# Expert rows and activations turned by VectorE in 32x32 blocks instead of by TensorE and ScalarE

## The diff under test

VectorE now turns both operands itself. Its transpose works on 32x32 blocks, so that a 128-row turn is made of parts of 32 partitions, each written to the quarter of the partitions to which its features belong. TensorE's three groups of turns and ScalarE's copies of them to SBUF go. The rows of the next expert are turned by VectorE after the last activation of an expert, when the gather has landed. The third round is one sequence again, and rows 64 to 127 of act_t[1] need no zeros any more.

```diff
 (scalar)
-            def hTe_out(n):
-                act.wait_ge(S["xt_ready"], n)
-                act.activation(hTe.rearrange("p (a k) s -> p a (k s)", a=2), PS[:, 5:7, 0:4 * CAP], ACT.Copy).then_inc(S["hTe_ready"], 1)
-
-            tA = bank(7).rearrange("p (k s) -> p k s", k=4)
...
-                        act.wait_ge(S["turned"], ne * 2 + 1)
-                        act.activation(actT[:, 0:4, :], tA[:, :, 0:CAP], ACT.Copy)
-                        act.activation(actT[:, 4:8, 64:CAP], tA[:, :, CAP:SLOTS], ACT.Copy).then_inc(S["actT_ready"], 1)
...
-                        act.wait_ge(S["turned"], ne * 2 + 2)
-                        act.activation(actT[:, 4:8, 0:64], tA[:, :, 0:64], ACT.Copy).then_inc(S["actT_ready"], 1)
-                        hTe_out(b * SELS + e + 2)
 (tensor)
-            def turn_rows(n, half, u):
-                pe.wait_ge(gath[u], half * 16)
-                for k in range(KD):
-                    mm = pe.transpose(bank(5 + k // 4, CAP, CAP * (k % 4)), xg[u][0:CAP, P * k:P * k + P], ident[0:CAP, 0:CAP])
-                mm.then_inc(S["xt_ready"], 1)
...
-                        rest = ((1, 0), (1, 1), (3, 0), (3, 1))
-                        gu_round(bank(2), rest, range(6))
-                        pe.wait_ge(S["act_full"], ne * 2 + 1)
-                        for k in range(4):
-                            mm = pe.transpose(bank(7, P, P * k), act_t[0][:, P * k:P * k + P], ident)
-                        mm.then_inc(S["turned"], 1)
-                        gu_round(bank(2), rest, range(6, KD))
+                        gu_round(bank(2), ((1, 0), (1, 1), (3, 0), (3, 1)))
...
-                        pe.wait_ge(S["act_full"], ne * 2 + 2)
-                        for k in range(4):
-                            mm = pe.transpose(bank(7, P, P * k), act_t[1][:, P * k:P * k + P], ident)
-                        mm.then_inc(S["turned"], 1)
-                        if u == 0:
-                            turn_rows(b * SELS + e + 2, b * (NE // 2) + i + 1, 1)
-                        else:
-                            turn_rows(b * SELS + e + 2, b * (NE // 2 + 1) + i + 2, 0)
 (vector)
+            def turn_rows(u):
+                rows = xg[u].rearrange("p (k x) -> p k x", k=KD)
+                for g in range(CAP // GRP):
+                    for q in range(4):
+                        ins = dve.transpose(hTe[32 * q:32 * q + 32, :, GRP * g:GRP * g + GRP],
+                                            rows[GRP * g:GRP * g + GRP, :, 32 * q:32 * q + 32])
+                ins.then_inc(S["hTe_ready"], 1)
+
+            def turn_act(half, parts):
+                a = act_t[half].rearrange("p (k x) -> p k x", k=4)
+                for j, (g, k) in enumerate(parts):
+                    for q in range(4):
+                        ins = dve.transpose(actT[32 * q:32 * q + 32, k:k + 4, GRP * g:GRP * g + GRP],
+                                            a[GRP * j:GRP * j + GRP, :, 32 * q:32 * q + 32])
+                ins.then_inc(S["actT_ready"], 1)
...
+                        dve.wait_ge(S["act_full"], ne * 2 + 1)
+                        dve.sem_inc(S["turn_may"], 1)
+                        turn_act(0, ((0, 0), (1, 0), (2, 0), (2, 4)))
...
+                        dve.wait_ge(S["act_full"], ne * 2 + 2)
+                        dve.sem_inc(S["turn_may"], 1)
+                        turn_act(1, ((0, 4), (1, 4)))
+                        if u == 0:
+                            dve.wait_ge(gath[1], (b * (NE // 2) + i + 1) * 16)
+                        else:
+                            dve.wait_ge(gath[0], (b * (NE // 2 + 1) + i + 2) * 16)
+                        dve.sem_inc(S["turn_may"], 1)
+                        turn_rows(1 - u)
```

More of the change, by code:

```diff
@@ L283, in build_step @@
         relu_done round_done router_ready row_ms rsumT_ready rsum_set s_ready sel_ready sidx_taken sig_done
-        slot5_set slot_ready slots_moved small_in smask_done sq_done stT_in strip_in sums_ready turned
+        slot5_set slot_ready slots_moved small_in smask_done sq_done stT_in strip_in sums_ready turn_may
         unused_done up_full vnew_in vtail_out wblk_done wcol_in wiT_in wi_out wo0_in wo1_in wv_in xg_done
-        xn_in xt_ready y_ready zero_rows zi_set zq_done zq_zero ztmp_in""".split()
+        xn_in y_ready zero_rows zi_set zq_done zq_zero ztmp_in""".split()
         S = {n: sem(n) for n in names}
@@ L748, in _ @@
             act.activation(rt_w, rt_w, ACT.Exp).then_inc(S["sel_ready"], 1)
-            def hTe_out(n):
-                act.wait_ge(S["xt_ready"], n)
-                act.activation(hTe.rearrange("p (a k) s -> p a (k s)", a=2), PS[:, 5:7, 0:4 * CAP], ACT.Copy).then_inc(S["hTe_ready"], 1)
-            tA = bank(7).rearrange("p (k s) -> p k s", k=4)
             def experts(b):
-                hTe_out(b * SELS + 1)
                 with act.Fori(0, NE // 2) as i:
@@ L1168, in experts @@
                 pick(b * SELS + 1, 0, 0)
-                turn_rows(b * SELS + 1, b * (NE // 2 + 1) + 1, 0)
                 pe.wait_ge(S["gT_done"], 1)
@@ L1452, in _ @@
             L(dve.tensor_copy(gT[0:NE, 4, :], bank(5, P)[0:NE]))
-            L(dve.memset(b_rows, 0.0))
-            dve.memset(act_t[1][64:P], 0.0).then_inc(S["gT_done"], 1)
+            dve.memset(b_rows, 0.0).then_inc(S["gT_done"], 1)
             def compare(e, u):
@@ L1474, in experts @@
                 index(b * SELS + 1, 0)
+                dve.wait_ge(gath[0], (b * (NE // 2 + 1) + 1) * 16)
+                dve.sem_inc(S["turn_may"], 1)
+                turn_rows(0)
                 with dve.Fori(0, NE // 2) as i:
```

## The program it belongs to

```python
def moe_ffn(h, w_router, b_router, w_gu, b_gu, w_down, b_down):
    x = h.reshape(-1, D_MODEL)                       # 536 tokens x 1024
    logits = (x @ w_router).astype(jnp.float32) + b_router
    top_v, top_e = lax.top_k(logits, TOP_EXPERTS)    # 4 of 32
    gates = jax.nn.softmax(top_v, axis=-1)
    ...
    def expert_block(args):
        xe, e = args
        gu = xe @ w_gu[e] + b_gu[e]                  # 1024 -> 2048
        gate = jnp.minimum(gu[:, :D_EXPERT], SWIGLU_LIMIT)
        up = jnp.clip(gu[:, D_EXPERT:], -SWIGLU_LIMIT, SWIGLU_LIMIT)
        act = (up + 1.0) * gate * jax.nn.sigmoid(SWIGLU_ALPHA * gate)
        return act @ w_down[e] + b_down[e]           # 1024 -> 1024
    ...
    y = jnp.zeros((N + 1, D_MODEL), jnp.float32).at[slot_tok].add(yb * slot_gate[:, None])[:N]
```

## Where the time went without the edit

| what | before |
|---|---|
| time, median of 3 runs | 1703.83 us (1700.35 to 1703.93) |
| the profiled execution's own time | 1704.17 us |
| its span in the trace | 1702.7 us |
| TensorE matmul busy | 1641.1 us (96%) |
| VectorE busy | 619.3 us (36%) |
| ScalarE busy | 307.7 us (18%) |
| moved by DMA | 510.61 MB, mean 300 GB/s |

### Profiler output for the unedited kernel

The page is one execution under the profiler, slowest core; times in us unless marked ns, Lnnn a source line. Parts: engine busy times, 40 slices in busy tenths (PEclk is TensorE's granted clock), DMA queues, the critical chain, the costliest instruction groups (busy, mean ns, idle before and its releaser), DMA issues. The chain is left out here.

```text
span 1702.7 us, 33604 instructions
## 1 busy us (share of the span) xinstructions
PE 1641.1 (96%) x13843; PEld 773.1 (45%) x13843; DVE 619.3 (36%) x1187; ACT 307.7 (18%) x618; POOL 213.8 (13%) x276
## 2 busy tenths in 40 slices
PE   7999999999999499999999999999999999999995
PEld 6578577776665333333333333333333333333332
DVE  3409937902422523333323332333233333323333
ACT  1400021004501111111121112111111111111112
POOL 3612500004400000000000000000000000000000
PEclk9999999996999599999999999999999999999996
DMA  4543754723081389999999999999999999999963
GB/s 164 183 155 120 254 207 148 241 88 118 8 324 74 126 325 400 392 404 393 390 404 397 398 388 401 391 398 390 399 392 393 395 400 395 383 401 394 395 253 114
DMA packets 70606, 510.61 MB, mean 300 GB/s; under 512 B 11266, under 2 KB 11714, under 8 KB 45330
## 3 DMA queue, kind: packets, MB, share of 16 engines
q1 hardware_dynamic: 60170, 485.61, 72.0%
q0 software_dynamic: 10384, 24.33, 6.0%
HBM read 491.74 MB, written 22.57 MB: 302 GB/s over the span
## 5 line engine op out<-in xcount | busy, mean ns | idle before, releaser
L1150 PE MATMUL PS<-weight_ring,region_experts 128*32 128x512 f32 x6144 | 680.1, 594 | 4.1 <-issue 2.9
L1150 PEld LDWEIGHTS PS<-weight_ring,region_experts 128*32 128x32 f32 x6144 | 198.8, 110 | 416.1 <-issue 413.2
L816 PE MATMUL PS<-region_x,region_w 128*128 128x268 f32 x1056 | 246.3, 393 | 2.0 <-ACT region_x L647 1.1
L1157 PE MATMUL PS<-weight_ring,act_turned 128*32 128x512 f32 x2048 | 232.2, 594 | 0.0
L816 PEld LDWEIGHTS PS<-region_x,region_w 128*128 128x128 f32 x1056 | 201.1, 192 | 44.2 <-issue 3.5
L1456 DVE TENSOR_TENSOR region_experts<-region_experts,region_x 128x640 bf16<-128x640 f32 x33 | 27.2, 826 | 402.3 <-DMA region_experts<-b_gu 402.0
L601 POOL DMA_INDIRECT y_acc<-region_x,idx_i x32 | 46.2, 1445 | 642.1 <-issue 642.1
L1157 PEld LDWEIGHTS PS<-weight_ring,act_turned 128*32 128x32 f32 x2048 | 63.3, 110 | 137.7 <-issue 134.0
L1163 PE MATMUL PS<-weight_ring,act_turned 128*32 128x256 f32 x2048 | 122.2, 379 | 0.0
L1163 PEld LDWEIGHTS PS<-weight_ring,act_turned 128*32 128x32 f32 x2048 | 66.6, 110 | 71.3 <-issue 38.3
L585 POOL DMA_INDIRECT region_x<-h_rows,idx_i x33 | 33.5, 1015 | 441.6 <-DVE idx_i L1470 428.5
(11 more groups left out here) (254 smaller groups left out, 1286.0 us busy)
## 6 DMA issues: line engine op xcount, KB each, us to landing
weight_ring<-w_gu SPq DMA_DIRECT2D x128, 2048.0 KB, 14.0
weight_ring<-w_down SPq DMA_DIRECT2D x64, 2048.0 KB, 16.6
region_w<-w_mt SPq DMA_DIRECT2D x33, 512.0 KB, 4.2
weight_ring<-cache_kT SPq DMA_DIRECT2D x64, 256.0 KB, 4.0
weight_ring<-cache_v SPq DMA_DIRECT2D x64, 256.0 KB, 3.9
weight_ring<-w_out SPq DMA_DIRECT2D x2, 2048.0 KB, 10.9
weight_ring<-bias_strip SPq DMA_DIRECT2D x1, 2560.0 KB, 12.1
region_x<-xT SPq DMA_DIRECT2D x4, 536.0 KB, 7.2
```

The lines of the kernel that those rows point to most:

```text
L816: mm = pe.matmul(PB[j % 2][0:rows, a, 0:HALF], lhs(k), rhs(k)[:, HALF * a:HALF * a + HALF], start=(k == 0), stop=(k == nk - 1))
L1150: mm = pe.matmul(out[GRP * j:GRP * j + GRP], hTe[:, k, GRP * g:GRP * g + GRP], weights(c)[:, k, :], start=(k == 0), stop=(k == KD - 1))
L1157: pe.matmul(bank(3)[GRP * j:GRP * j + GRP], actT[:, k, GRP * g:GRP * g + GRP], w_dn[:, k, 512 * q:512 * q + 512], start=(k == 0), stop=(k ...
```

## Forecast, written ahead of the run

The prediction took TensorE and the weight transfers as both full in the expert stage. TensorE would save up to 32 us, the transfers give back all but 3 us: 1701 us, range 1676 to 1716.

## On the chip

Run time went up by 0.66%.

| what | before | after |
|---|---|---|
| time, median | 1703.88 us (4 runs, 1700.35 to 1706.07) | 1715.03 us (4 runs, 1712.67 to 1716.64) |
| ratio to before, 95% interval | | 1.0066 (1.0045 to 1.0087) |
| the profiled execution's own time | 1704.17 us | 1714.73 us |
| its span | 1702.7 us | 1713.2 us |
| first expert's first round ends at | 599.04 us | 599.73 us |

The change makes the kernel 0.66% slower, 11 us. The end of an expert's first round is read from the five small matmuls that make the row indices and stand directly behind that round. Of the 10.5 us between the two spans, 1050.68 - 1041.14 = 9.5 us come out of the 31 periods, 0.3 us from each.

What follows compares the result with a forecast made beforehand.

Steps and rivals of the forecast that it cites:

- TensorE saves up to about 1 us per expert, since the turns by VectorE end before TensorE needs them: Expert stage: VectorE's last turns end before today's matmuls do, saving TensorE up to about 1 us per expert, 32 us.
- The transfers give back nearly all: Expert stage: TensorE then waits longer for weights, whose bytes are unchanged, leaving 3 us gained of 32 us.
- VectorE has the room: VectorE, busy 309 of 1000 us, can take the added turns, 7.8 us per expert, or 11.4 us with fixed cost.
- The rival that the forecast named: VectorE's 4-byte turns cost twice the shuffle's rate; rows end 2 us late per expert, about 1765 us; slower 0.23.

## Review

### Why the prediction was wrong

**The main cause.** TensorE gave up its turns and then waited for VectorE's turns for longer than its own had lasted. Without turns and without waits TensorE needs 31.27 us for an expert (the first period, from one expert's first round to the next one's, of the kernel with all turns left out), and with its own turns 33.38 us, so the turns that went gave back 2.11 us. The changed kernel's period is 33.89 us, so 2.62 us were lost again: 1.87 us in two recorded waits for turned activations, 0.13 us before the first round, behind the turned rows, and, by difference, 0.62 us in the starts after these stops. The kernel before had also lost 0.21 us per expert (33.59 - 33.38), which went when its weights' bytes were halved, and the changed kernel does not lose it: it is slower by 2.62 - 2.11 - 0.21 = 0.30 us. So the period went from 33.59 to 33.89 us, 9.5 us in 31 periods.

How much of this is the transfers' doing was measured by halving the bytes of the weights: then the changed kernel takes 1700.55 us and the kernel before 1698.31 us, so that the change costs 2.2 us and not 11. The difference shows in one place. With all bytes a scatter takes 10.5 us to land; VectorE must see it before it makes the next indices, and the 16 turns of the first half end late, for a wait of 0.86 us (59.9 us less 32 times 1.01, over 32). With half the bytes it lands in 5.4 us, and the wait is 0.41 us. 0.45 us in 31 periods are 14 us, and 1715.03 - 1700.55 = 14.5 us is what the changed kernel loses to the full weight traffic. The kernel before loses 4.5 us to it.

Two steps of the forecast failed, and either of them alone turns its gain of 3 us into a loss. With the transfers out of the way VectorE's turns still cost more than they give (the 2.2 us above). With VectorE's turns left out altogether the transfers still give back more than all: 1712.2 us, against 1702.6 us for the kernel before beside it. The stated range, 1676 to 1716 us, reaches to the measured 1715.03 us by its width and not by its reasons: its only way to a slower kernel was another one.

**"TensorE saves up to about 1 us per expert, since the turns by VectorE end before TensorE needs them": wrong, the first step that failed.** The forecast put a turn of 128 columns at 0.16 us, or 0.26 us with a fixed cost of 0.1 us, and one of 256 at up to 0.43 us. Measured are 0.302 and 0.435 us. 16 turns take 5.05 us and 8 take 2.51 us. Beyond that, the forecast looked only at the turns after the last activation. It left out the 16 turns ahead of the first down half, which stand in a chain scatter, indices, up half, product, turns, and are the last to arrive there. It also compared the end of the eight turns with the moment at which TensorE started the second half in the kernel before, with its own turns still ahead of it. TensorE, rid of them, now stands there sooner: the chain ends about when it used to, and the second half is 1.01 us late in every expert, where the forecast had it 0.5 to 1.3 us earlier than before. With the transfers out of the way the change saves nothing: 33.45 us per expert against 33.38 us.

**"The transfers give back nearly all": right that they are the next limit, wrong that they only take back the gain; the second step that failed.** In the kernel before the first eleven periods are 33.38 us to the hundredth, which is TensorE's own pace, and the last twenty 33.70 us in the mean. With half the bytes all periods are 33.38 us and the kernel is 4.5 us faster than the kernel before on the same chip. So TensorE's pace and the transfers' pace lay 0.3 us apart. The forecast took the transfers' time for an expert as given, 33.5 us, however TensorE asks for it. It is not. With all turns left out, TensorE needs 31.3 us in the one period that holds no wait, and the kernel still takes 1712.2 us, its last twenty periods at 34.0 us. With half of the activations' turns left out it is 1711.5 us, with the scatter's wait taken out of VectorE's chain 1711.6 us, and in both waits for weights came (63.4 and 13.9 us) where waits for VectorE had gone. Over stretches of 200 us the transfers delivered 394 to 397 GB/s in the kernel before; in these three it was 395 to 399 GB/s in the first stretch and then 386 to 393 GB/s, while TensorE waited for weights. In the two kernels with turns left out the granted clock also fell now and then after TensorE's long waits; in the one without the scatter's wait it was full, and its last twenty periods took 34.01 us.

**"VectorE has the room": right, and beside the point.** It is busy 679 of 1000 us after the change. What counts is when the turns end, not what share of the time they fill. With all 36 turns made beside the work, so that nothing waits for them, the kernel takes 1710.6 us, and without any 1712.2 us: the turns' mere presence costs nothing that can be measured.

**The rival that the forecast named** was a 4-byte turn at half the shuffle's rate, for 1765 us. It did not come: the shuffle moves a column in 1.27 ns (1.95 us for 1536), and from 128 to 256 columns a turn takes 0.133 us more, 1.04 ns per column. What the forecast had too small is the fixed part, 0.302 - 0.133 = 0.169 us, paid 36 times per expert, 6.1 us. The Trainium skill (Vector Engine (DVE) Microarchitecture Reference, "5.2 Measured stream behaviour on trn2") has, for built-in operations with one or two sources, 1.0417 ns per column and about 75 ns for each instruction; this trace agrees on the first figure for turns and measures 169 ns in the place of the second.

**Which part costs.** With activations alone turned by VectorE, and rows by TensorE as before, the kernel takes 1715.4 us, the whole loss. With rows alone turned by VectorE it takes 1706.0 us, 1.0022 of before (1.0006 to 1.0038): its 12 turns of 256 columns, 5.4 us, end 2.3 us before the next expert's first round starts (1429.83 against 1432.09 us in its timeline).

**What stays open.** Why the same bytes need about 34.0 us per expert when TensorE asks for them sooner, and 33.7 us in the kernel before. VectorE's turns are not the reason: without any turn the kernel takes 1712.2 us and with all turns made beside the work 1710.6 us. The clock is not the whole reason either, since 34.01 us were also measured at the full clock. The times at which requests for weights, gathers and scatters fall on the queue are a candidate, and no run here varied them by themselves. Nor was the order of the loads changed, and no kernel without turns ran at half the bytes, which would give the pace with both limits away.

### What to carry to other kernels

Before taking work off an engine that is busy throughout, measure the next limit by itself: here leaving the turned work out altogether would have shown that no gain was to be had (1712.2 us), and halving the bytes that the transfers' pace lay only 0.3 us above TensorE's. When a whole-width operation of one engine becomes many small ones of another, count the fixed cost of each (0.17 us here) along the chain that ends in the waiting engine, and begin that chain at the last thing that it depends on, which was a scatter and not the activation. A landing time well above a transfer's own time (14.8 us for 5.3 us worth of bytes) warns that a small transfer on the critical path may pay for the queue as well: the scatter here took 10.5 us beside the full traffic and 5.4 us beside half of it.

### What the runs showed of the hardware

- A turn of only 32 partitions by 128 columns of 4 bytes takes 0.302 us on VectorE. The change makes one for each pair of a source and a target quarter, and 16 of them take 5.05 us. The Trainium skill (VectorE: DVE Perf Modes, "The three transpose paths") has 311 ns for 128x128 in bf16, in blocks of 32x32; this trace has nearly the same time for a quarter of the partitions at four bytes. TensorE's four 128x128 turns took 0.66 us together in the kernel before.
- The DMA share was 1.00 in the kernel before at 395 GB/s, in the changed kernel at 391 GB/s with no recorded wait for weights, and without turns at 392 GB/s with 57 us of waits before the first round, which the nearly same kernel with half of the activations' turns has for weights. The share does not tell whether the transfers are what is waited for; the landing times (14.8 us and 10.7 us) and TensorE's waits do.
- An indirect scatter of 96 rows landed in 5.4 us beside transfers of 208 GB/s and in 10.5 us beside 391 GB/s.
- TensorE's granted clock fell for a while from its full level to the lower one, 1.2 GHz, in nine periods of the kernel without turns, as the engine had waited 2.1 to 3.0 us there (0.57 in the mean over the 4 us behind 854 us); these periods took 35.3 to 36.1 us. Other waits of that length, the one of 3.00 us among them, had no such fall.
